# One ring through two stages, and tensors of TensorE on 256-byte lines of SBUF

## The chip, the cores and the metric

The kernel runs on one core of a Trainium2 chip. The metric is the time of one execution on the device in microseconds (us); a kernel's time is the median of its runs.

## The reference

One layer of a streaming encoder with 2048 positions of width 1024, 16 meta positions ahead of them, all in float32. Cut to what matters here:

```python
h = rmsnorm(concat(meta, x), norm_mix)
a_lin, a_gate, pb, cb, cc, cx, g_a, g_b, g_c = split(h @ w_in)            # 1024 -> 6144
y_a = silu(layernorm(causal_dwconv(a_lin * sigmoid(a_gate), conv_w) + conv_b)) @ w_conv_out
y_b = grouped(mean over 2, 4, 8, 16 positions - self)(pb) @ pool_w * pool_scale
y_c = (cb * causal_dwconv3(cc * cx)) @ w_sc_out
merged = sigmoid(g_a) * y_a + sigmoid(g_b) * y_b + sigmoid(g_c) * y_c
x = x + merged @ w_out
hf = rmsnorm(x, norm_ffn)                                                # then top 1 of 4 groups,
x = x + sum over the 2 chosen of 32 experts: w * (silu(hf @ w1[e]) * (hf @ w3[e])) @ w2[e]
out = rmsnorm(x, final_norm)
```

## The kernel before

The program has four blocks, one after the other, each ended by a barrier of all five engines (line 201 stands for the first): the mixer, `project_and_route`, the experts, and `finish`.

Each matrix product in float32 is made of three products of float32r halves: a value is split in a high half (a cast) and a low half (value minus high), and `three_products` (L158 to L160) adds high by high, high by low and low by high into one PSUM bank. Each of the three is a weight load of 128 columns and a matmul of 512 columns, in a few places of 264.

**The mixer** takes four chunks of 512 positions. A chunk is 60 units of weights, of 512 KB each in most cases, in a fixed order: 8 units of branch A, 12 of branch C, then for each of four groups g one of the pool branch, four gates and two of small output products, 8 gates of A, and 4 units for A's output. Unit n goes through slot n % 4 of a ring: SyncE (SP) loads `raw` once GpSimd (POOL) has finished unit n - 4, ScalarE (ACT) casts it into `w_hi` (`split`, L329) once TensorE (PE) has used unit n - 4, and POOL subtracts into `w_lo` (L462). PE multiplies 24 matmuls a unit against `h_hi` and `h_lo`, whose rows k have 528 columns (16 of context, 512 of the chunk). VectorE (DVE) does nearly all the rest: the 31 taps of the convolution (`taps`, L503), the sums of the pool branch, which end in `d_hi` and `d_lo` (L596, L600), the layer norm that ends in `sa_hi` and `sa_lo`, and the gated sums into `m`. PE's small product with `d_hi` waits for `d_ready`. After the last output product of a chunk DVE adds into `m` (L652, L655), ACT stores `m` to `merged` in DRAM (L349, 2 MB), and after the last chunk it waits for that store to land before the block ends.

**`project_and_route`** takes 16 tiles of 128 positions. Its first steps: SP loads the first tile of `merged` (L965) and then six of eight rows of `w_out` through the two halves of `wo_raw` (two were loaded at the program's start), ACT casts each (L1078), DVE subtracts (L1194, `wo_split`), ACT and POOL split the tile (`m_hi` L1050, `m_lo` L1001). PE takes tile 0 row by row as `wo_lo` becomes ready, then tiles 1 to 15 whole, 48 matmuls each. Ahead of its split of tile 1, POOL makes some constants (L1020 to L1029), fills `table` in DRAM by four DMAs (L1033) and waits until these have landed. ACT issues five DMAs of constants (L1081 to L1085) after its last cast of `w_out`.

**The experts** run 50 blocks of 128 assignments, at least one for each of 32 experts. A block is 24 matmuls up (`w13`, with the tokens `xg_hi`, `xg_lo` as the stationary side), 8 transposes of the next block, and 12 matmuls down (`wd`, with `hid_hi`, `hid_lo` stationary). A new expert's 3 MB of weights are split by ACT and DVE while the block ahead runs.

Where the operands of TensorE begin in SBUF, as bytes past a multiple of 256, in the program before:

| product | stationary | moving |
|---|---|---|
| projections of h, row k | `w_hi`, `w_lo`: 128 | `h_hi`, `h_lo`: 64, 128, 192, 0 and again, as k goes from 0 to 7 |
| A's and C's output, pool | `w_hi`, `w_lo`: 128 | `sa`, `sc`, `d`: 128 |
| `project_and_route` | `m_hi`, `m_lo`: 0 | `wo_hi`, `wo_lo`: 0 |
| experts, up | `xg_hi`, `xg_lo`: 96 | `w13`: 0 |
| experts, down | `hid_hi`, `hid_lo`: 128 | `wd`: 0 |

## Time and profile before

| | |
|---|---|
| median of 3 runs | 2199.12 us (2197.05 to 2200.94) |
| the profiled execution, its own time | 2203.71 us |
| its span in the trace | 2202.0 us |
| mixer, from first to last matmul | about 1313 us, to 1323 |
| from the mixer's last matmul to tile 1 of `project_and_route` | 42.0 us |
| tiles 1 to 15 | 213 us |
| experts | about 507 us |

The page tells for each engine how long it was busy; a group of instructions has a count, a mean duration, and the idle time ahead of it with what ended it. A matmul's duration in the trace overlaps the next one's, so its pace is read from start to start in the timeline.

### The profile page before, as it was taken

The numbers are of one execution on the slowest core, as the hardware profiler recorded it, in microseconds if no ns is written. First come the engines' busy times: TensorE is split into PE (matmuls) and PEld (weight loads), VectorE is DVE, ScalarE is ACT, GpSimd is POOL, SyncE is SP. The second block draws the span as 40 slices with busy tenths as digits, with TensorE's granted clock in tenths as the row PEclk, the third lists the DMA queues.
The fourth block names the chain that finished last, engine by engine and source line by source line (L and its number), as shares of the span: only waits on it lengthen the run. The fifth ranks groups of instructions, "written<-read, shape, count | busy, mean of one in ns | idle before, by whom it ended". The sixth has DMA issues, their size and how long they took to land. (4 is left out here: it accounts for less than half of the span.)

```text
span 2202.0 us, 30085 instructions
## 1 busy us (share of the span) xinstructions
PE 2024.7 (92%) x9598; PEld 1669.5 (76%) x9599; DVE 1552.8 (71%) x2146; ACT 807.3 (37%) x1110; POOL 1013.3 (46%) x678
## 2 busy tenths in 40 slices
PE   6999999999999999999999995999749999999970
PEld 6998888878788877888877883888637877777760
...
GB/s 213 96 79 101 95 89 172 96 85 95 89 104 164 96 85 95 98 96 125 92 94 87 101 39 194 144 147 228 125 143 214 218 203 286 265 214 330 289 173 322
DMA packets 364636, 329.36 MB, mean 150 GB/s; under 512 B 22676, under 2 KB 330032, under 8 KB 364544
## 3 DMA queue, kind: packets, MB, share of 16 engines
...
q8 instruction: 58, 0.95, 0.2%
...
HBM read 286.34 MB, written 62.16 MB: 158 GB/s over the span
## 5 line engine op out<-in xcount | busy, mean ns | idle before, releaser
L462 POOL TENSOR_TENSOR w_lo<-raw,w_hi 128x1024 fp32r<-128x1024 f32 (+1 forms) x240 | 629.1, 2622 | 674.8 <-ACT w_hi L329 674.8
L158 PE MATMUL ps_mix<-h_hi,w_hi 128*128 128x512 f32 (+1 forms) x1696 | 636.4, 375 | 3.0 <-DVE h_lo L485 1.6
L159 PE MATMUL ps_mix<-h_lo,w_hi 128*128 128x512 f32 (+1 forms) x1696 | 636.1, 375 | 0.0
L160 PE MATMUL ps_mix<-h_hi,w_lo 128*128 128x512 f32 (+1 forms) x1696 | 633.6, 374 | 0.0
L503 DVE SCALAR_TENSOR_TENSOR acc<-u,conv_taps,acc 128x512 f32<-128x512 f32 x480 | 541.2, 1168 | 1.3
L158 PEld LDWEIGHTS ps_mix<-h_hi,w_hi 128*128 128x128 f32 x1696 | 320.0, 189 | 66.9 <-issue 3.7
L159 PEld LDWEIGHTS ps_mix<-h_lo,w_hi 128*128 128x128 f32 x1696 | 319.7, 188 | 61.2 <-issue 1.9
L160 PEld LDWEIGHTS ps_mix<-h_hi,w_lo 128*128 128x128 f32 x1696 | 320.2, 189 | 58.4
L329 ACT CAST w_hi<-raw 128x1024 fp32r<-128x1024 f32 (+1 forms) x240 | 241.0, 1005 | 242.1 <-PE ps_mix L160 242.0
L158 PE MATMUL ps_moe<-w_hi,xg_hi 128*128 128x512 f32 x392 | 163.5, 417 | 22.2 <-DVE xg_lo L1595 14.9
L1542 DVE TENSOR_TENSOR w_lo<-w_raw,w_hi 128x1024 fp32r<-128x1024 f32 x128 | 151.1, 1222 | 41.4 <-ACT w_hi L1487 40.5
L159 PE MATMUL ps_moe<-w_lo,xg_hi 128*128 128x512 f32 x392 | 159.1, 406 | 0.0
L160 PE MATMUL ps_moe<-w_hi,xg_lo 128*128 128x512 f32 x392 | 158.6, 405 | 0.0
L1433 POOL DMA_INDIRECT x<-y_sb,y_place x54 | 94.2, 1745 | 96.7 <-issue 38.9
L158 PE MATMUL ps_out<-wo_hi,m_hi 128*128 128x512 f32 x256 | 106.5, 416 | 26.8 <-POOL m_lo L1001 23.3
L1487 ACT CAST w_hi<-w_raw 128x1024 fp32r<-128x1024 f32 x128 | 124.3, 1044 | 2.0 <-DMA w_raw<-in_w 2.0
L158 PEld LDWEIGHTS ps_moe<-w_hi,xg_hi 128*128 128x128 f32 x392 | 76.1, 194 | 44.4 <-DVE xg_lo L1595 14.9
L1001 POOL TENSOR_TENSOR m_lo<-m_raw,m_hi 128x1024 fp32r<-128x1024 f32 x16 | 38.1, 2380 | 153.1 <-ACT m_hi L1050 153.1
L160 PE MATMUL ps_out<-wo_hi,m_lo 128*128 128x512 f32 x256 | 101.8, 398 | 0.0
L159 PE MATMUL ps_out<-wo_lo,m_hi 128*128 128x512 f32 x256 | 101.8, 397 | 0.0
L160 PEld LDWEIGHTS ps_moe<-w_hi,xg_lo 128*128 128x128 f32 x392 | 76.2, 194 | 18.6
L159 PEld LDWEIGHTS ps_moe<-w_lo,xg_hi 128*128 128x128 f32 x392 | 76.2, 194 | 16.3
...
## 6 DMA issues: line engine op xcount, KB each, us to landing
raw<-in_w_in SPq DMA_DIRECT2D x192, 512.0 KB, 3.8
w_raw<-in_w SPq DMA_DIRECT2D x128, 512.0 KB, 7.0
...
```

The lines of the kernel that those rows point to most:

```text
L158: pe.matmul(out, w_hi, x_hi, start=start, stop=False)
L159: pe.matmul(out, w_hi, x_lo, start=False, stop=False)
L160: return pe.matmul(out, w_lo, x_hi, start=False, stop=stop)
L329: act.copy(w_hi[s][:, 0:ks, :], raw[s][:, 0:ks, :]).then_inc(hi_made, 1)
L462: pool.tensor_tensor(w_lo[s][:, 0:ks, :], raw[s][:, 0:ks, :], w_hi[s][:, 0:ks, :].bitcast(F32), ALU.subtract).then_inc(lo_made, 1)
L503: dve.scalar_tensor_tensor(out=acc[:, i, :], in0=src, scalar=conv_taps[:, k, i:i + 1], in1=acc[:, i, :], op0=ALU.mult, op1=ALU.add).then_i ...
L1001: pool.tensor_tensor(m_lo[s % 2][:, :, :], m_raw[s % 4][:, :, :], m_hi[s % 2][:, :, :].bitcast(F32), ALU.subtract).then_inc(m_lo_done, 1)
L1433: pool.indirect_dma_start(out=x2, out_offset=bass.IndirectOffsetOnAxis(ap=place[i][:, 0:1], axis=0), in_=y_sb[:, i, :], in_offset=None, bo ...
L1487: act.copy(w13_hi[p][:, k, :], w13_raw[p][:, k, :]).then_inc(w13_hi_done[p], 1)
L1542: dve.tensor_tensor(w13_lo[p][:, k, :], w13_raw[p][:, k, :], w13_hi[p][:, k, :].bitcast(F32), ALU.subtract).then_inc(w13_split[p], 1)
```

## The change

The ring of the mixer runs on into the next stage. Units 240 to 249 are added behind the last chunk's: 240 to 243 and 245 to 248 are the eight rows of `w_out`, 244 and 249 are tiles 0 and 1 of `merged`. The mixer splits units up to 246, the next block the two last rows of `w_out`, and tile 1 in its usual place. The halves of `w_out` stand where `rows`, `h_hi`, `h_lo`, `u` and `v` stood, so rows 0 to 5 of it are written once the last gate of A has been computed. POOL instead of DVE subtracts for `w_out`. `wo_raw` and its loads at the start are gone. ACT no longer waits for the last store of `merged`; SP waits for it in the next block, ahead of the load of tile 2.

The placement: a class `Top` puts `raw`, two of the four slots of `w_hi` and `w_lo`, `rows`, `h_hi`, `h_lo`, `u` and `v` at the top of SBUF at fixed addresses, and `on_line` fills up to the next multiple of 256 bytes ahead of other tensors. A row of `h_hi` and `h_lo` has 64 + 512 columns, the context in the last 16 of the 64. With this the stationary and moving operands of all rows of the table above begin at 0, but for the products of chunk 0 with 264 columns (moving 192 and 224, before 64 k and 32 + 64 k). Number and order of TensorE's instructions stay.

```diff
...
+LINE = 256
+
+H0 = LINE // 4
+HW = H0 + TC
...
+def on_line(nc, ctx, name):
+
+    short = -((nc.sbuf_base + 31) // 32 * 32) % LINE
+    if short:
+        ctx.enter_context(nc.sbuf_tensor(f"short_of_{name}", [P, short // 4], F32))
...
+WO_UNIT = [240, 241, 242, 243, 245, 246, 247, 248]
+FIRST_UNIT, SECOND_UNIT, BY_MIXER, ALL_UNITS = 244, 249, 247, 250
...
+        slot = 4 * D
+        rows, h, u, v = 4 * slot, 4 * KD * HW, 4 * KC * (UC + TC), 4 * KC * W
+        self.at = (nc.sbuf_top - (rows + 2 * h + u + v + 2 * RING * slot)) // LINE * LINE
+        self.raw = [at_top(f"raw{i}", i * slot, [P, KD, P]) for i in range(RING)]
+        self.hi, self.lo = ([at_top(f"w_{name}{i}", (RING + first + i) * slot, [P, KD, P], F32R) for i in range(2)]
+                            for name, first in (("hi", 0), ("lo", 2)))
+        at = 2 * RING * slot
+        self.rows = at_top("rows", at, [P, 4, D])
+        self.h_hi = at_top("h_hi", at + rows, [P, KD, HW], F32R)
+        self.h_lo = at_top("h_lo", at + rows + h, [P, KD, HW], F32R)
+        self.u = at_top("u", at + rows + 2 * h, [P, KC, UC + TC])
+        self.v = at_top("v", at + rows + 2 * h + u, [P, KC, W])
+        self.wo_hi, self.wo_lo = ([at_top(f"wo_{name}{k}", at + (2 * k + q) * slot, [P, D], F32R) for k in range(KD)]
+                                  for q, name in enumerate(("hi", "lo")))
...
     def load(self, sp, n):
+        if n in WO_UNIT:
+            sp.dma_start(self.raw[n % RING][:, :, :].rearrange("p k n -> p (k n)"),
+                         self.w_out[:, WO_UNIT.index(n), :]).then_inc(self.raw_loaded[n % RING], 16)
+            return
+        if n in (FIRST_UNIT, SECOND_UNIT):
+            t = (FIRST_UNIT, SECOND_UNIT).index(n)
+            sp.dma_start(self.raw[n % RING][:, :, :], self.merged[:, :, t * P:(t + 1) * P]).then_inc(self.raw_loaded[n % RING], 16)
...
-        h_hi, h_lo = sb("h_hi", [P, KD, W], F32R), sb("h_lo", [P, KD, W], F32R)
...
-            for k in range(2):
-                sp.dma_start(wo_raw[:, k, :], w_out.rearrange("a (k p) n -> p (a k) n", p=P)[:, k, :]).then_inc(wo_loaded[k], 16)
-            for n in range(RING, CH * UNITS):
+            for n in range(RING, ALL_UNITS):
                 sp.wait_ge(lo_made, n - RING + 1)
+                if n == FIRST_UNIT:
+                    sp.wait_ge(merged_stored, 16)
...
-                if n >= CH * UNITS:
-                    return
                 s = n % RING
                 act.wait_ge(raw_loaded[s], loaded(n))
+                if n in WO_UNIT:
+
+                    act.wait_ge(turned, CH * 8)
+                    act.wait_ge(tile_done, tile_ga(CH - 1, KD - 1))
+                    act.copy(top.wo_hi[WO_UNIT.index(n)][:, :], raw[s][:, :, :].rearrange("p k n -> p (k n)")).then_inc(hi_made, 1)
+                    return
                 if n >= RING:
-                    act.wait_ge(tile_done, unit_done(n - RING))
+                    act.wait_ge(tile_done, unit_done(n - (2 * RING if n == FIRST_UNIT else RING)))
...
+            for n in range(CH * UNITS + RING, BY_MIXER):
+                split(n)
             store_merged(CH - 1)
-            act.wait_ge(merged_stored, CH * 16)
...
+            for n in range(CH * UNITS, BY_MIXER):
+                s = n % RING
+                pool.wait_ge(hi_made, n + 1)
+                if n == FIRST_UNIT:
+                    pool.tensor_tensor(w_lo[s][:, :, :], raw[s][:, :, :], w_hi[s][:, :, :].bitcast(F32),
+                                       ALU.subtract).then_inc(lo_made, 1)
+                else:
+                    k = WO_UNIT.index(n)
+                    pool.tensor_tensor(top.wo_lo[k][:, :], raw[s][:, :, :].rearrange("p k n -> p (k n)"),
+                                       top.wo_hi[k][:, :].bitcast(F32), ALU.subtract).then_inc(lo_made, 1)
...
-                group(out, hi, lo, range(KD), h_hi[:, :, N_META:W], h_lo[:, :, N_META:W]).then_inc(tile_done, 1)
+                group(out, hi, lo, range(KD), h_hi[:, :, H0:HW], h_lo[:, :, H0:HW]).then_inc(tile_done, 1)
...
-                at = slice(q * WH, (q + 1) * WH)
+                at = slice(H0 - N_META + q * WH, H0 - N_META + (q + 1) * WH)
...
+                if not (isinstance(g, int) and g * 4 + s < 2):
+                    sp.dma_start(m_raw[i][:, :, :], merged_v[:, :, bass.ds(g * 4 * P + s * P, P)]).then_inc(m_loaded[i], 16)
...
-            for k in range(2, KD):
-                sp.wait_ge(wo_split, k - 1)
-                sp.dma_start(wo_raw[:, k % 2, :], wo_v[:, k, :]).then_inc(wo_loaded[k % 2], 16)
             load(0, 1)
+            sp.wait_ge(top.merged_stored, CH * 16)
...
-            split(0, 0)
+            pool.sem_inc(m_lo_done, 1)
+            for n in range(BY_MIXER, SECOND_UNIT):
+                k = WO_UNIT.index(n)
+                pool.wait_ge(hi_made, n + 1)
+                pool.tensor_tensor(wo_lo[k][:, :], m_raw[n % RING][:, :, :].rearrange("p k n -> p (k n)"),
+                                   wo_hi[k][:, :].bitcast(F32), ALU.subtract).then_inc(lo_made, 1)
...
-            for k in range(KD):
-                act.wait_ge(wo_loaded[k % 2], (k // 2 + 1) * 16)
-                act.copy(wo_hi[:, k, :], wo_raw[:, k % 2, :]).then_inc(wo_hi_done, 1)
-                if k == 1:
-                    split(0, 0)
+            act.sem_inc(m_hi_done, 1)
+            for n in range(BY_MIXER, SECOND_UNIT):
+                act.wait_ge(raw_loaded[n % RING], loaded(n))
+                act.copy(wo_hi[WO_UNIT.index(n)][:, :], m_raw[n % RING][:, :, :].rearrange("p k n -> p (k n)")).then_inc(hi_made, 1)
...
-                dve.wait_ge(wo_hi_done, k + 1)
-                dve.tensor_tensor(wo_lo[:, k, :], wo_raw[:, k % 2, :], wo_hi[:, k, :].bitcast(F32),
-                                  ALU.subtract).then_inc(wo_split, 1)
...
-                        pe.wait_ge(wo_split, k + 1)
+                        pe.wait_ge(lo_made, WO_UNIT[k] + 1)
...
```

Two engines' programs at the end of the mixer and the start of the next block. POOL before (`raw` here and below is the ring; L201 is the barrier, L1001 the split of a tile of `merged`):

```order
L201 UNCONDITIONAL_BRANCH
L996 UNCONDITIONAL_BRANCH [waits barrier_Pool_Activation_PE_DVE_SP_gather]
L1001 TENSOR_TENSOR m_lo<-m_raw,m_hi 128x1024 [waits m_hi_done]
L1020 IOTA no_one 128x512
L1021 IOTA iota_i 128x32
L1023 IOTA assigned 128x2 x2
L1024 MEMSET ones 128x128
L1025 MEMSET msum 128x64
L1026 MEMSET record 128x16
L1029 AFFINE_SELECT before<-ones 128x128 [waits made]
L1033 DMA table<-no_one 32x512 x4
L1001 TENSOR_TENSOR m_lo<-m_raw,m_hi 128x1024 [waits m_hi_done,scattered1,scattered0]
```

POOL with the change (L530 are rows of `w_out`, L526 is tile 0, L256 the barrier, the first L1072 tile 1):

```order
L530 TENSOR_TENSOR wo_lo_70<-raw_49,wo_hi_62 128x1024 [waits hi_made]
L530 TENSOR_TENSOR wo_lo_71<-raw_50,wo_hi_63 128x1024 [waits hi_made]
L530 TENSOR_TENSOR wo_lo_72<-raw_51,wo_hi_64 128x1024 [waits hi_made]
L530 TENSOR_TENSOR wo_lo_73<-raw_52,wo_hi_65 128x1024 [waits hi_made]
L526 TENSOR_TENSOR w_lo_55<-raw_49,w_hi_53 128x1024 [waits hi_made]
L530 TENSOR_TENSOR wo_lo_74<-raw_50,wo_hi_66 128x1024 [waits hi_made]
L530 TENSOR_TENSOR wo_lo_75<-raw_51,wo_hi_67 128x1024 [waits hi_made]
L256 UNCONDITIONAL_BRANCH
L1067 UNCONDITIONAL_BRANCH [waits barrier_Pool_Activation_PE_DVE_SP_gather]
```

and behind the barrier (the names ending in 76 and 77 are the last two rows of `w_out`):

```order
L1094 TENSOR_TENSOR wo_lo_76<-raw_52,wo_hi_68 128x1024 [waits hi_made]
L1094 TENSOR_TENSOR wo_lo_77<-raw_49,wo_hi_69 128x1024 [waits hi_made]
L1096 IOTA no_one 128x512
L1097 IOTA iota_i 128x32
L1099 IOTA assigned 128x2 x2
L1100 MEMSET ones 128x128
L1101 MEMSET msum 128x64
L1102 MEMSET record 128x16
L1105 AFFINE_SELECT before<-ones 128x128 [waits made]
L1109 DMA table<-no_one 32x512 x4
L1072 TENSOR_TENSOR w_lo_56<-raw_50,w_hi_54 128x1024 [waits m_hi_done,scattered1,scattered0]
```

Six rows of `w_out` and tile 0 have moved ahead of the barrier, two rows stand behind it in tile 0's old place, and the split of tile 1 still waits for the fill of `table`.

ACT before, from the mixer's last cast on:

```order
L329 CAST w_hi<-raw 128x1024 [waits tile_done,raw_loaded3]
L349 DMA merged<-m 128x8x512 [waits merged_ready]
L201 UNCONDITIONAL_BRANCH [waits merged_stored]
L1043 UNCONDITIONAL_BRANCH [waits barrier_Pool_Activation_PE_DVE_SP_release]
L1078 CAST wo_hi<-wo_raw 128x1024 [waits wo_loaded0]
L1078 CAST wo_hi<-wo_raw 128x1024 [waits wo_loaded1]
L1050 CAST m_hi<-m_raw 128x1024 [waits m_loaded0]
L1078 CAST wo_hi<-wo_raw 128x1024 [waits wo_loaded0]
L1078 CAST wo_hi<-wo_raw 128x1024 [waits wo_loaded1]
```

ACT with the change:

```order
L381 CAST wo_hi_62<-raw_49 128x1024 [waits tile_done,turned,raw_loaded0]
L381 CAST wo_hi_63<-raw_50 128x1024 [waits tile_done,turned,raw_loaded1]
L381 CAST wo_hi_64<-raw_51 128x1024 [waits tile_done,turned,raw_loaded2]
L381 CAST wo_hi_65<-raw_52 128x1024 [waits tile_done,turned,raw_loaded3]
L386 CAST w_hi_53<-raw_49 128x1024 [waits tile_done,raw_loaded0]
L381 CAST wo_hi_66<-raw_50 128x1024 [waits tile_done,turned,raw_loaded1]
L381 CAST wo_hi_67<-raw_51 128x1024 [waits tile_done,turned,raw_loaded2]
L406 DMA merged<-m 128x8x512 [waits merged_ready]
L256 UNCONDITIONAL_BRANCH
L1119 UNCONDITIONAL_BRANCH [waits barrier_Pool_Activation_PE_DVE_SP_release]
L1157 CAST wo_hi_68<-raw_52 128x1024 [waits raw_loaded3]
L1157 CAST wo_hi_69<-raw_49 128x1024 [waits raw_loaded0]
```

The casts of six rows and of tile 0 now stand ahead of the last store of `merged`, and no wait for `merged_stored` stands ahead of the barrier.

## Rows read from the trace of the kernel before

**Rows 1.** The page's busy time of the engines: us, share of the span, count.
```profile
PE 2024.7 (92%) x9598; PEld 1669.5 (76%) x9599; DVE 1552.8 (71%) x2146; ACT 807.3 (37%) x1110; POOL 1013.3 (46%) x678
```
**Rows 2.** Two stages: us, busy (x count) by engine, clock, DMA share, GB/s.
```profile
1323.00:1365.00 42.00, 15.16 (x51) 10.72 (x49) 11.26 (x12) 10.36 (x10) 8.92 (x14) 0.73 0.67 223
...
1630.00:2137.00 507.00, 482.63 (x2254) 388.39 (x2254) 366.87 (x432) 311.80 (x429) 278.11 (x344) 0.98 0.80 244
```
**Rows 3.** Timeline of PE in chunk 1, branch A: start, duration, instruction.
```profile
371.83 0.39 PE L159 MATMUL ps_mix<-h_lo,w_hi 128*128 128x512 f32 x1
...
382.95 0.40 PE L159 MATMUL ps_mix<-h_lo,w_hi 128*128 128x512 f32 x1
```
**Rows 4.** Timeline of PE, output products of A in the last chunk.
```profile
1302.05 0.40 PE L158 MATMUL ps_mix<-sa_hi,w_hi 128*128 128x512 f32 x1
...
1322.48 0.39 PE L158 MATMUL ps_mix<-sa_hi,w_hi 128*128 128x512 f32 x1
```
**Rows 5.** Timeline of PE in the project_and_route stage.
```profile
1399.79 0.39 PE L158 MATMUL ps_out<-wo_hi,m_hi 128*128 128x512 f32 x1
...
1402.96 0.39 PE L160 MATMUL ps_out<-wo_hi,m_lo 128*128 128x512 f32 x1
```
**Rows 6.** Timeline of PE in one block of the experts, up and down.
```profile
1779.19 0.48 PE L158 MATMUL ps_moe<-w_hi,xg_hi 128*128 128x512 f32 x1
...
1779.98 0.39 PE L158 MATMUL ps_moe<-w_hi,xg_hi 128*128 128x512 f32 x1
...
1784.67 0.39 PE L160 MATMUL ps_moe<-w_hi,xg_lo 128*128 128x512 f32 x1
...
1786.00 0.39 PE L159 MATMUL ps_moe<-wd_lo,hid_hi 128*128 128x512 f32 x1
...
1788.32 0.40 PE L160 MATMUL ps_moe<-wd_hi,hid_lo 128*128 128x512 f32 x1
...
1788.70 0.48 PE L158 MATMUL ps_moe<-w_hi,xg_hi 128*128 128x512 f32 x1
```
**Rows 7.** PE by group and shape: count, busy us, mean ns.
```profile
L159 PE MATMUL ps_mix<-h_lo,w_hi 128*128 128x512 f32 x1376 | 544.6, 396 | 0.0
```
**Rows 8.** Three more stretches, columns as in rows 2.
```profile
367.00:482.60 115.60, 115.60 (x501) 93.80 (x499) 115.10 (x115) 27.34 (x33) 55.62 (x21) 1.00 0.41 127
1303.00:1323.00 20.00, 20.00 (x90) 16.50 (x88) 9.99 (x14) 0.08 (x1) 2.40 (x1) 1.00 0.00 1
1997.00:2042.00 45.00, 40.83 (x185) 32.25 (x185) 39.79 (x45) 34.87 (x47) 24.96 (x30) 0.96 1.01 323
```
**Rows 9.** Timeline of DVE ahead of the first d_lo of chunk 1.
```profile
478.16 0.75 DVE L503 SCALAR_TENSOR_TENSOR acc<-u,conv_taps,acc 128x512 f32<-128x512 f32 x1
...
479.42 2.91 DVE L503 SCALAR_TENSOR_TENSOR acc<-u,conv_taps,acc 128x512 f32<-128x512 f32 x1
```
**Rows 10.** Timeline of PE where it waits for d.
```profile
484.03 0.47 PE L158 MATMUL ps_mix<-d_hi,w_hi 128*128 128x512 f32 x1 [1.06 <-issue]
...
554.52 0.47 PE L158 MATMUL ps_mix<-d_hi,w_hi 128*128 128x512 f32 x1 [0.85 <-issue]
```
**Rows 11.** Timeline of all engines from the mixer's end to tile 1.
```profile
1324.88 0.38 ACTq L349 DMA_DIRECT2D merged<-m  x1
1332.49 1.99 ACT L1078 CAST wo_hi<-wo_raw 128x1024 fp32r<-128x1024 f32 x2 [29.41 <-PEq L201]
...
1337.83 2.34 POOL L1001 TENSOR_TENSOR m_lo<-m_raw,m_hi 128x1024 fp32r<-128x1024 f32 x1 [32.27 <-ACT m_hi L1050]
...
1340.23 0.79 PE L158 MATMUL ps_out<-wo_hi,m_hi 128*128 128x512 f32 x1 [16.91 <-POOL m_lo L1001]
...
1342.21 2.28 POOL L1033 DMA_DIRECT2D table<-no_one  x4
```
**Rows 12.** The same timeline, the first matmul of tile 1.
```profile
1364.93 0.80 PE L158 MATMUL ps_out<-wo_hi,m_hi 128*128 128x512 f32 x1 [6.44 <-POOL m_lo L1001]
```
**Rows 13.** DMA issues: KB each, median us from issue to landing.
```profile
table<-no_one POOLq DMA_DIRECT2D x4, 64.0 KB, 4.3
```

More of the change, by code:

```diff
@@ L160, in three_products, with __init__, at_top, below @@
     return pe.matmul(out, w_lo, x_hi, start=False, stop=stop)
+class Top:
+    def __init__(self, nc, ctx):
+        def at_top(name, at, shape, dt=F32):
+            return nc.alloc_sbuf_tensor_at(name, shape, dt, offset=self.at + at)
+        slot = 4 * D
[12 more added lines that the diff above has]
+                                  for q, name in enumerate(("hi", "lo")))
+        self.raw_loaded = [ctx.enter_context(nc.semaphore(f"raw_loaded{i}")) for i in range(RING)]
+        self.hi_made, self.lo_made, self.merged_stored = [
+            ctx.enter_context(nc.semaphore(name)) for name in ("hi_made", "lo_made", "merged_stored")]
+    def below(self, nc):
+        assert nc.sbuf_base <= self.at
 class MixWeights:
-    def __init__(self, nc, ctx, w_in, w_conv_out, pool_w, w_sc_out):
-        self.raw = [ctx.enter_context(nc.sbuf_tensor(f"raw{i}", [P, KD, P], F32)) for i in range(RING)]
-        self.raw_loaded = [ctx.enter_context(nc.semaphore(f"raw_loaded{i}")) for i in range(RING)]
+    def __init__(self, top, w_in, w_conv_out, pool_w, w_sc_out, w_out, merged):
+        self.raw, self.raw_loaded = top.raw, top.raw_loaded
+        self.w_out = w_out.rearrange("a (k p) n -> p (a k) n", p=P)
+        self.merged = merged.rearrange("j p t -> p j t")
         self.w_in, self.conv_out, self.sc_out = [w.rearrange("a (k p) n -> p (a k) n", p=P)
@@ L193, in load, with mixer @@
         sp.dma_start(raw[:, :, :], self.w_in[:, :, first:first + P]).then_inc(done, 16)
-def mixer(nc, ident, x, meta, norm_mix, conv_w, conv_b, conv_ln_g, conv_ln_b, pool_scale, sc_w, w_out, wo_raw,
-          wo_loaded, weights, merged):
-    raw, raw_loaded = weights.raw, weights.raw_loaded
+def mixer(nc, ident, x, meta, norm_mix, conv_w, conv_b, conv_ln_g, conv_ln_b, pool_scale, sc_w, top, weights, merged):
+    raw, raw_loaded, hi_made, lo_made, merged_stored = top.raw, top.raw_loaded, top.hi_made, top.lo_made, top.merged_stored
+    h_hi, h_lo, u, v, rows = top.h_hi, top.h_lo, top.u, top.v, top.rows
     ctx = ExitStack()
@@ L877, in load, with project_and_route @@
                          ).then_inc(self.w13_loaded[slot][part], 16)
-def project_and_route(nc, ctx, ident, x, merged, w_out, norm_ffn, w_group, b_group, w_router, b_router,
-                      x2, hf, table, weights, wo_raw, wo_loaded):
+def project_and_route(nc, ctx, ident, x, merged, norm_ffn, w_group, b_group, w_router, b_router,
+                      x2, hf, table, weights, top):
     rec_all = ctx.enter_context(nc.sbuf_tensor("rec_all", [P, NT, REC], F32))
@@ L924, in project_and_route @@
         ps = inner.enter_context(nc.psum_tensor("ps_out", [P, 8, 512], F32))
+        top.below(nc)
         m_loaded = [sem(f"m_loaded{i}") for i in range(4)]
@@ L1047, in split @@
                 act.wait_ge(m_loaded[s % 4], g * 16 + (s // 4 + 1) * 16)
+                if isinstance(g, int) and g * 4 + s == 1:
+                    act.wait_ge(raw_loaded[SECOND_UNIT % RING], loaded(SECOND_UNIT))
                 if s >= 2:
@@ L1190, in step @@
                     choose(g, s - 2)
-            for k in range(KD):
-                dve.wait_ge(wo_hi_done, k + 1)
-                dve.tensor_tensor(wo_lo[:, k, :], wo_raw[:, k % 2, :], wo_hi[:, k, :].bitcast(F32),
-                                  ALU.subtract).then_inc(wo_split, 1)
             dve.wait_ge(made, 3)
@@ L1750, in build @@
         ident = kept.enter_context(nc.sbuf_tensor("ident", [P, P], F32))
-        wo_raw = kept.enter_context(nc.sbuf_tensor("wo_raw", [P, 2, D], F32))
-        wo_loaded = [kept.enter_context(nc.semaphore(f"wo_loaded{i}")) for i in range(2)]
-        with ExitStack() as stage:
-            mix = MixWeights(nc, stage, w_in, w_conv_out, pool_w, w_sc_out)
-            mixer(nc, ident, x, meta, norm_mix, conv_w, conv_b, conv_ln_g, conv_ln_b, pool_scale, sc_w, w_out,
-                  wo_raw, wo_loaded, mix, merged)
+        top = Top(nc, kept)
+        mixer(nc, ident, x, meta, norm_mix, conv_w, conv_b, conv_ln_g, conv_ln_b, pool_scale, sc_w, top,
+              MixWeights(top, w_in, w_conv_out, pool_w, w_sc_out, w_out, merged), merged)
         weights = ExpertWeights(nc, kept, w1, w3, w2)
-        rec_all, counts = project_and_route(nc, kept, ident, x, merged, w_out, norm_ffn, w_group, b_group,
-                                            w_router, b_router, x2, hf, table, weights, wo_raw, wo_loaded)
+        rec_all, counts = project_and_route(nc, kept, ident, x, merged, norm_ffn, w_group, b_group,
+                                            w_router, b_router, x2, hf, table, weights, top)
         experts(nc, ident, rec_all, counts, hf, table, weights, wts, x2)
```

53 lines of the change are left out of this document (29 added, 24 removed).

## The prediction

> **What bounds the kernel now.** I read the page's busy times first [rows 1]: PE is busy for 92% of the span, so anything it waits for or is slow at is on the path, unless another engine stands behind it. Then the stretches by stage, to see where the other 8% lie [rows 2]: in the 42 us between the mixer's last matmul and tile 1 of the next stage PE works 15 us, and in the experts 24 of 507 us are idle. The mixer itself is full [rows 8]: in 115.6 us of it PE never stops.
>
> So the second question is how fast PE runs where it runs. The timeline gives the time from one matmul's start to another's; all of these have 512 columns, and the granted clock is 1.00 around rows 3 and 4 [rows 8] and 0.98 over the experts [rows 2], so PE's clock doesn't make the differences. The reader should divide:
> - projections, 48 intervals: 382.95 - 371.83 = 11.12 us, 231.7 ns each [rows 3];
> - A's output, 90 intervals: 20.43 us, 227.0 ns [rows 4];
> - merged by w_out, 14 intervals: 3.17 us, 226.4 ns [rows 5];
> - experts up, 20 intervals from 1779.98 to 1784.67: 234.5 ns; down, 10 intervals from 1786.00 to 1788.32: 232.0 ns [rows 6].
>
> Set beside the table of places in SBUF: where stationary and moving side stand at the same distance from a line and keep it (128 and 128, or 0 and 0) the pace is 226 to 227; where they differ (64 k against 128, 96 against 0, 128 against 0) it is 232 to 234.5. The traffic of the DMAs doesn't sort them: it is 0.00 of the engines' time around rows 4 but 0.41 around rows 3 [rows 8], and the whole experts stage has 0.80 [rows 2]. That last sentence speaks a little for traffic as the cause too, so the sorting by address is a reading of five points and no more.
>
> **The hand-over, part by part.** T0 is the start of the mixer's last matmul, 1322.93 (two intervals after the last of [rows 4]). Before: ACT issues the store of merged at T0 + 1.95 and the next block begins at T0 + 9.6; then tile 0 is loaded, cast and subtracted (POOL, 2.34 us), PE starts at T0 + 17.3 [rows 11]; its tile 0 waits for the rows of w_out, and tile 1 starts at 1364.93, T0 + 42.0, after 6.4 us of waiting for POOL [rows 12].
>
> After: nothing but DVE's last addition and the issue of the store (0.38 us) stands ahead of the barrier. For the barrier itself no row stands alone; I put 0.4 us, between 0 and 1. So the block begins at T0 + 2.7, and tile 0 with rows 0 to 5 of w_out is ready then: PE starts about 14 us earlier. Its 48 matmuls take 48 x 0.227 = 10.9 us. PE has been idle, and in the 42 us before the granted clock averaged 0.73 [rows 2], so part of tile 0 will run at the lower clock; tile 0's first matmul then took 0.79 us where others take 0.39 [rows 5, 11]; 6 us of it would cost 3 us and PE is through at T0 + 14 to 17. This cost is hidden, because POOL is later. Behind the barrier POOL waits for ACT's cast (1.0), subtracts two rows of w_out (2 x 2.4, as its one subtraction in the tail took [rows 8]), makes constants (2.0, from 1337.83 + 2.34 to 1342.21), issues four DMAs (the last of them 1.8 after the first, [rows 11]), waits 4.3 for the landing [rows 13], and splits tile 1 (2.34): 1.0 + 4.8 + 2.0 + 6.1 + 2.4 = 16.3. Tile 1 starts at T0 + 19.0. ACT issues five DMAs of constants ahead of its cast for tile 1. At the 0.38 us of the store's issue they are nothing; even at 1.8 us each they would be over by T0 + 14 and the cast still ahead of POOL, so it isn't late. SP holds the load of tile 2 until the store has landed, some T0 + 9; PE needs that tile at T0 + 30.
>
> What is added in the mixer's tail: seven casts and seven subtractions while PE does A's output. In 20 us there POOL had one subtraction of 2.40 us and DVE was busy for 9.99 [rows 8]. That one is POOL's last old unit and begins the stretch; seven more take 16.8 us, from about 1305.6 to 1322.4, ahead of DVE's end. DVE's tap takes 0.75 us alone and 2.91 where it finds POOL at work [rows 9], so the two share something. If DVE's additions and POOL's subtractions take turns, a POOL step is 2.4 + 0.7 = 3.1, seven are 21.7, and POOL ends at 1327.3, 1.7 us later than the block would otherwise begin. The Trainium skill (SBUF — State Buffer, "SBUF: two separate sides") says that a DVE operation with two SBUF inputs and a GpSimd operation that reads SBUF exclude each other for a whole instruction. By that rule the turns are certain and the 1.7 us are paid; rows 9 agree with it. I take 1.5 of the 1.7: tile 1 at T0 + 20.5. **Gain 42.0 - 20.5 = 21.5 us**, between 13 (rival C) and 23.
>
> The two loads of w_out at the program's start go, 1 MB behind the ring's first loads. Before T0 nothing of PE waited for them: nothing, either way, within 1 us.
>
> **The places in SBUF.** There are 1376 projections of each of three kinds, 4128 of 512 columns [rows 7]: 172 units of 24, 28 in chunk 0 and 48 in each other. If each falls from 231.7 to 226.7, the middle of rows 4 and 5, a unit gives 0.12 us. Not all of it arrives. From 367 to 482.6 DVE is busy for 115.10 of 115.60 us [rows 8]: it doesn't wait for PE once, and at the end PE waits for its d (1.06 us, [rows 10]). In that stretch PE does 21 units; a faster PE only waits longer there. In group 2 PE waits again (0.85, [rows 10]), and what it does in between is two units against a fixed row of DVE's steps. The same in chunks 2 and 3; in chunk 0 only the second of the two is there. So 3 x (48 - 23) + 26 = 101 units give: 101 x 24 x 5.0 ns = **12.1 us**; 71 units x 0.12 = 8.5 us go into these waits. The bounds are 0 and 20.6.
>
> The 960 projections of 264 columns keep mixed offsets: no row shows what theirs do, 0, within 1.5 us. The products of sa, sc and w_out stand alike before and after: 0.
>
> In the experts the pace could fall by 7.8 ns in 24 matmuls and 5.3 ns in 12, 0.25 us a block. A block that waits for nothing takes 1788.70 - 1779.19 = 9.51 us [rows 6]. Where new experts follow each other it is 45.0 / 4 = 11.25, with DVE busy 39.8 of 45 and the DMA engines all of it [rows 8]; there PE's pace buys nothing. 49 blocks of 9.51 are 466 of the 507 us [rows 2]; the other 41, at 1.74 a block, make 24 blocks of the slow kind, and 25 of PE's own: 6.2 us. Some is given back when a quicker block leaves the next weights less time. I take **4 us**, between 0 and 12.
>
> **The sum**: 21.5 + 12.1 + 4 = 37.6. Against the profiled execution, 2203.7 - 37.6 = 2166.1; that execution is 4.6 us above the median of the runs, so for the median 2199.1 - 37.6 = 2161.5.
>
> **The rivals.**
> A. The places do nothing; the pace differs for another reason (what DVE, POOL and the DMAs do meanwhile). For it: the experts, with the most traffic, are slowest [rows 2, 6]. Against: 227.0 and 226.4 come from a quiet and from a busy stage. Time: 2199.1 - 21.5 = 2177.6. The Trainium skill stands on this side: the same page and section say that PE never waits on anyone in SBUF, and TensorE: Matmul & The Clock Gate, "Back-to-back issue gap", gives N/2.4 + 2.5, some 216 ns, whatever the address. By that rule none of rows 3 to 6 should differ; they do, so the trace doesn't agree as it stands.
> B. DVE's stretch shrinks with PE's, because its long taps are those that POOL blocks and POOL goes by PE's pace. Then the mixer keeps all 20.6: 2153.0. Against: the subtractions in it stay the same number.
> C. In the tail DVE waits a full subtraction for each addition: 0.7 + 2.4 + 0.7 = 3.8 a product in place of 2.72, eight times, 8.6 us, and PE with it since its banks come free by DVE. Gain 13 in place of 21.5: 2170.
> D. Slower: with every operand at 0, both of PE's reads and the writes of ACT, POOL and DVE meet in the same part of SBUF, and the pace gets worse. It would hit 4128 matmuls and 49 x 36 of the experts, 5.9 us for each ns over 232; it outweighs the hand-over, by over 4.4 us, from 236.4 ns on. At 238: 2199.1 - 21.5 + 35.4 = 2213. Against: rows 5 have both at 0 and the best pace.
>
> **How the numbers follow.** The forecast has 0.57, A 0.18, B 0.10, C 0.10, D 0.03, the rest 0.02. The forecast's own range is 2153 to 2170; A must be in the range and B only in part, so 2150 to 2178. A measurement of this kernel tells about 0.2%, 4.4 us. All but D and half of the rest end below that: faster 0.95, same 0.02, slower 0.03.
>
> **What would show it.** The hand-over: PE's idle time at the mixer's end near 3 us in place of 16.9, and tile 1 about 20.5 us after the last product of sa, waiting for POOL behind the fill of table. The pace: 48 intervals in chunk 1 in 10.9 us in place of 11.1, up in the experts 227 in place of 234.5. The waits for d at group 0 of chunks 1 to 3 longer, by 21 x 0.12 = 2.5 us, from 1.1 to 3.6; if they stay, B holds. If the pace stays at 232, A. The prediction is wrong above all if the equal-distance reading fails: I have no row of a projection at 0 with a stationary side at 0.

## The result

The changed kernel takes 2173.4 us (median of four runs, 2169.4 to 2173.5) against 2200.0 before: ratio 0.9871, interval 0.9854 to 0.9888, 26.6 us. I had forecast 37.6. Its profiled execution has a span of 2171.6, before 2202.0. The page after:

```profile
span 2171.6 us, 30097 instructions
...
PE 1996.3 (92%) x9598; PEld 1666.8 (77%) x9599; DVE 1547.3 (71%) x2138; ACT 806.8 (37%) x1110; POOL 1028.9 (47%) x686
```

PE has the same 9598 instructions as in [rows 1] and is busy for 28.4 us less. Where the 30.4 us of span come from, by starts of matmuls (before, after):

| piece | before | after | saved | forecast |
|---|---|---|---|---|
| start to the mixer's last matmul | 1322.9 | 1320.7 | 2.2 | 12.1 |
| from there to tile 1 of project_and_route | 42.0 | 19.0 | 23.0 | 21.5 |
| tile 1 to the experts' first product | 265.3 | 266.1 | -0.8 | 0 |
| experts, first product to last | 511.3 | 503.4 | 7.9 | 4 |
| the rest | 60.5 | 62.4 | -1.9 | 0 |

These are one execution of each kernel. The one of before was some 4 us above its median, and two more executions with the mixer of after (experiments 4 and 7) reached its last matmul at 1319.5 and 1318.3, so there it kept 3.5 and 4.6.

The same stretches by engine (the hand-over; the experts; DVE's stretch ahead of the first d of chunk 1; the mixer's tail), columns as in [rows 2]:

```profile
1321.00:1340.00 19.00, 11.58 (x50) 9.23 (x50) 2.59 (x4) 3.04 (x3) 12.68 (x16) 1.00 0.87 273
1605.80:2109.20 503.40, 477.61 (x2266) 388.83 (x2266) 366.63 (x431) 311.49 (x429) 283.18 (x346) 0.98 0.81 246
363.00:481.20 118.20, 113.23 (x500) 93.46 (x498) 117.70 (x116) 28.33 (x35) 53.96 (x22) 0.99 0.42 129
1301.00:1321.00 20.00, 20.00 (x89) 16.30 (x87) 14.17 (x14) 7.05 (x7) 20.00 (x8) 1.00 0.59 183
```

**The pace came.** The group of [rows 7], then 48 intervals of the timeline in chunk 1:

```profile
L174 PE MATMUL ps_mix<-h_lo,w_hi 128*128 128x512 f32 x1376 | 535.4, 389 | 0.0
```
```profile
366.13 0.39 PE L174 MATMUL ps_mix<-h_lo,w_hi 128*128 128x512 f32 x1
...
377.01 0.39 PE L174 MATMUL ps_mix<-h_lo,w_hi 128*128 128x512 f32 x1
```

10.88 us for 48, 226.7 ns each, where [rows 3] gave 231.7. Over the whole mixer, from start to start, projections fell from 231.7 to 226.8 on the mean, up in the experts from 234.3 to 228.8. The 4128 products alone are worth 20.2 us. The mixer kept 2.2 of it.

**The waits took it.** The first d of chunk 1 in the timeline of PE, which answers to [rows 10]:

```profile
475.62 0.39 PE L174 MATMUL ps_mix<-h_lo,w_hi 128*128 128x512 f32 x1
481.41 0.76 PE L173 MATMUL ps_mix<-d_hi,w_hi 128*128 128x512 f32 x1 [5.18 <-issue]
481.97 0.63 PE L174 MATMUL ps_mix<-d_lo,w_hi 128*128 128x512 f32 x1
482.40 0.63 PE L175 MATMUL ps_mix<-d_hi,w_lo 128*128 128x512 f32 x1
```

PE is idle for 5.18 us where it was 1.06, and behind the wait a matmul takes 0.63 us, from start to start 0.43: the lower of its two clocks, 1.2 GHz. The granted clock of that place, in the wait and behind it:

```profile
476.00:481.40 5.40, 0.23 (x2) 0.02 (x1) 5.40 (x9) 1.21 (x2) 1.61 (x1) 0.85 0.44 127
481.50:488.50 7.00, 7.00 (x21) 5.53 (x22) 7.00 (x11) 0.91 (x1) 0.00 (x0) 0.64 0.07 22
```

The clock falls 1.6 us before the wait ends and stands at its lower level for 6.8 us, 5.2 of them behind the wait. Chunks 2 and 3 have the same (from 800.5 and 1125.0 us): start to start 5.56 and 5.56 us in place of 1.37 and 1.37, and 6.8 us at the lower level each time. The mixer of before has no such place behind its waits for d.

**The hand-over**, timeline without PE's rows but its two first, answering to [rows 11, 12]; the mixer's last matmul T0 is at 1320.68:

```profile
1321.90 1.64 DVE L723 TENSOR_TENSOR m<-m,tmp 128x512 f32<-128x512 f32 x1
1323.58 0.38 ACTq L406 DMA_DIRECT2D merged<-m  x1
...
1324.92 4.33 ACTq L1159 DMA_DIRECT2D w_log<-in_w_router  x1
...
1325.58 4.76 POOL L1094 TENSOR_TENSOR wo_lo<-raw,wo_hi 128x1024 fp32r<-128x1024 f32 x2 [2.59 <-ACT wo_hi L1157]
1329.28 5.56 ACTq L1160 DMA_DIRECT2D b_log<-in_b_group  x1
...
1331.72 2.29 POOL L1109 DMA_DIRECT2D table<-no_one  x4
...
1336.03 1.04 ACT L1128 CAST w_hi<-raw 128x1024 fp32r<-128x1024 f32 x1 [9.57 <-issue]
1337.26 2.34 POOL L1072 TENSOR_TENSOR w_lo<-raw,w_hi 128x1024 fp32r<-128x1024 f32 x1 [3.25 <-ACT w_hi L1128]
```
```profile
1324.57 0.47 PE L173 MATMUL ps_out<-wo_hi,w_hi 128*128 128x512 f32 x1 [3.50 <-PEq L256]
1339.65 0.59 PE L173 MATMUL ps_out<-wo_hi,w_hi 128*128 128x512 f32 x1 [3.92 <-POOL w_lo L1072]
```

PE is idle for 3.50 us in place of 16.91, and tile 1 comes at T0 + 19.0. But in this execution POOL waits for ACT's cast, not for the fill of table: ACT was held for 4.33 and 5.56 us in the issue of two DMAs of constants, of 128 and 2 KB.

### The profile page after: what moved, and what is told of

Read it like the earlier page. It is cut to its first block and busy times, and to the rows that moved or that the text cites. A ratio compares the mean times of both kernels' runs of the same rounds, so it can differ in the third digit from the quotient of the medians.

```text
span 2171.6 us, 30097 instructions
## 1 busy us (share of the span) xinstructions
PE 1996.3 (92%) x9598; PEld 1666.8 (77%) x9599; DVE 1547.3 (71%) x2138; ACT 806.8 (37%) x1110; POOL 1028.9 (47%) x686
## 5 line engine op out<-in xcount | busy, mean ns | idle before, releaser
L520 POOL TENSOR_TENSOR w_lo<-raw,w_hi 128x1024 fp32r<-128x1024 f32 (+1 forms) x240 | 619.4, 2582 | 682.4 <-ACT w_hi L386 682.4
L174 PE MATMUL ps_mix<-h_lo,w_hi 128*128 128x512 f32 (+1 forms) x1696 | 627.0, 370 | 0.0
L175 PE MATMUL ps_mix<-h_hi,w_lo 128*128 128x512 f32 (+1 forms) x1696 | 626.9, 370 | 0.0
L571 DVE SCALAR_TENSOR_TENSOR acc<-u,conv_taps,acc 128x512 f32<-128x512 f32 x480 | 527.0, 1138 | 1.3
L173 PE MATMUL ps_out<-wo_hi,w_hi 128*128 128x512 f32 x256 | 104.7, 409 | 7.4 <-POOL w_lo L1072 3.9
L175 PE MATMUL ps_out<-wo_hi,w_lo 128*128 128x512 f32 x256 | 100.9, 394 | 0.0
L174 PE MATMUL ps_out<-wo_lo,w_hi 128*128 128x512 f32 x256 | 100.4, 392 | 0.0
L1072 POOL TENSOR_TENSOR w_lo<-raw,w_hi 128x1024 fp32r<-128x1024 f32 x15 | 35.8, 2384 | 105.8 <-ACT w_hi L1128 105.8
```

The lines of the kernel that those rows point to most:

```text
L173: pe.matmul(out, w_hi, x_hi, start=start, stop=False)
L174: pe.matmul(out, w_hi, x_lo, start=False, stop=False)
L175: return pe.matmul(out, w_lo, x_hi, start=False, stop=stop)
L520: pool.tensor_tensor(w_lo[s][:, 0:ks, :], raw[s][:, 0:ks, :], w_hi[s][:, 0:ks, :].bitcast(F32), ALU.subtract).then_inc(lo_made, 1)
L571: dve.scalar_tensor_tensor(out=acc[:, i, :], in0=src, scalar=conv_taps[:, k, i:i + 1], in1=acc[:, i, :], op0=ALU.mult, op1=ALU.add).then_i ...
L1072: pool.tensor_tensor(m_lo[s % 2][:, :, :], m_raw[s % 4][:, :, :], m_hi[s % 2][:, :, :].bitcast(F32), ALU.subtract).then_inc(m_lo_done, 1)
```

## The experiments

**1. The places alone.** The kernel before with on_line, rows of h of 64 + 512 columns, and nothing of the ring.

```diff
+            if dt == F32R or shape[-1] == TC:
+                on_line(nc, ctx, name)
-        h_hi, h_lo = sb("h_hi", [P, KD, W], F32R), sb("h_lo", [P, KD, W], F32R)
+        h_hi, h_lo = sb("h_hi", [P, KD, HW], F32R), sb("h_lo", [P, KD, HW], F32R)
```

> The kernel before with nothing of the ring's change: w_hi, w_lo, sa, sc, d and the experts' xg and hid halves begin at 0 past a 256-byte line, rows of h's halves have 64 + 512 columns. Theory P (places set the pace, but in chunks 1 to 3 the time saved ahead of group 0's d goes into PE's wait for d, and the longer wait costs clock): projections at 226.8 ns in place of 231.7, waits of about 5.6 us start to start at group 0 of chunks 1 to 3 with some us at the lower clock behind each, the mixer only 2 us shorter, the experts 6: 2192. Rival N (the slow growth of the waits has to do with the ring's change): waits near 3.9 us and no lower clock, 2182. Rival A (places do nothing): 2200.

Measured: 2197.8 us, ratio 0.9994 (0.9982 to 1.0007). The pace is 226.8 and the time doesn't move. PE's row for the first d:

```profile
481.66 0.76 PE L168 MATMUL ps_mix<-d_hi,w_hi 128*128 128x512 f32 x1 [5.19 <-issue]
```

Rival N of the expectation falls. The waits are there with their low clock, without the ring. So both belong to the places, and half of the change is worth nothing by itself. Theory P had the waits and the mixer right (1.8 us shorter) but missed the total, 2192, by 6 us: the 6 us that it gave to the experts aren't in the median.

**2. The ring alone.** The kernel after with its tensors about where they were: w, sa, sc, d and the halves of w_out 128 bytes behind a line, rows of h at 192, 0, 64 and 128 in turn, xg at 96.

```diff
-        self.at = (nc.sbuf_top - (rows + 2 * h + u + v + 2 * RING * slot)) // LINE * LINE
+        self.at = (nc.sbuf_top - (rows + 2 * h + u + v + 2 * RING * slot)) // LINE * LINE - OFF
-H0 = LINE // 4
+H0 = 16
```

> The changed kernel with its ring, but places as before: w, sa, sc, d and w_out's halves at 128, rows of h with 528 columns at 192, 0, 64 and 128 in turn, the experts' xg at 96 and hid at 128. Theory P: projections at about 232 ns, waits at group 0 of 1.4 us as before, no lower clock in the mixer, and the whole hand-over gain of 23 us: 2177. If the ring's tail costs the mixer something, less.

Measured: 2175.3 us, 0.9896 (0.9875 to 0.9917): the whole result within its interval. Projections 231.9 ns, mixer's end 1323.2, tile 1 18.2 us after it, no low clock in the mixer, and PE's wait as before:

```profile
484.59 0.47 PE L174 MATMUL ps_mix<-d_hi,w_hi 128*128 128x512 f32 x1 [0.98 <-issue]
```

**3. Take eight taps out of DVE's stretch.** If DVE's row of steps ahead of the first d is the bound, less of it frees PE. The taps go behind the d's of groups 0 to 2, where DVE has time.

```diff
-                    taps(3)
+                    taps(1 if ch else 3)
-                        taps(12 - 3 - g)
+                        taps(12 - 3 - g + ((4, 2, 2)[g] if ch else 0))
```

> The changed kernel, with eight of DVE's taps moved in chunks 1 to 3 from ahead of group 0's d to behind it (four in group 0, two each in groups 1 and 2). A tap that nothing blocks takes 0.66 us of DVE, so d comes 5.3 us sooner. Theory P: the wait of 5.6 us start to start at group 0 falls to about 1 us, the granted clock stays up, and 3 x (4.3 + 2.2) = 19 us come back: 2154. Rival (DVE has no room behind it either, the wait moves to groups 1 to 3 or to the layer norm): less than 8 us, over 2165.

Measured: 2152.7 us, 0.9788 (0.9766 to 0.9811), 20.7 us below the kernel after. The mixer ends at 1298.1, DVE's stretch takes 110.4 us in place of 118.6, and PE doesn't wait for the d of group 0:

```profile
476.36 0.39 PE L175 MATMUL ps_mix<-h_hi,w_lo 128*128 128x512 f32 x1
476.59 0.39 PE L173 MATMUL ps_mix<-d_hi,w_hi 128*128 128x512 f32 x1
```

**4. The fill of table first.** By the prediction POOL's chain, with table's landing at its end, holds tile 1. Here the constants and the fill stand ahead of POOL's last two subtractions of w_out.

```diff
-            for n in range(BY_MIXER, SECOND_UNIT):
-                k = WO_UNIT.index(n)
-                pool.wait_ge(hi_made, n + 1)
...
+            for n in range(BY_MIXER, SECOND_UNIT):
+                k = WO_UNIT.index(n)
+                pool.wait_ge(hi_made, n + 1)
```

> The changed kernel, with POOL's constants and the four DMAs that fill the table ahead of its subtractions for the last two rows of w_out, not behind. Theory: tile 1 waits only for this queue of POOL's; the landing then runs beside the subtractions, tile 1 starts 4 us sooner and PE's wait of 4.3 us there all but goes: 2170. Rival (the last rows of w_out come too late for tile 0 of PE, which waits in place of tile 1): no gain, 2173.

Measured: 2173.4 us, 0.9887 (0.9866 to 0.9909), and tile 1 at T0 + 19.3: no gain. The theory missed; the rival had the time right but not the cause, since PE's tile 0 didn't wait for rows of w_out and tile 1 still waited. POOL was ready earlier and waited longer for ACT:

```profile
1323.70 4.69 ACTq L1158 DMA_DIRECT2D w_log<-in_w_router  x1
1328.42 5.62 ACTq L1159 DMA_DIRECT2D b_log<-in_b_group  x1
...
1336.34 2.35 POOL L1072 TENSOR_TENSOR w_lo<-raw,w_hi 128x1024 fp32r<-128x1024 f32 x1 [4.62 <-ACT w_hi L1127]
```

**5. What the low clock costs.** 18 matmuls whose result is thrown away stand ahead of the wait for the first d in chunks 1 to 3.

```diff
+                        if ch and j == 0:
+                            for _ in range(18):
+                                pe.matmul(ps[:, 7, :], hi[:, 0, :], h_hi[:, 0, H0:HW], start=True, stop=True)
```

> The changed kernel, where PE does 18 matmuls of 512 columns into an unused bank (their result is thrown away) between the gates of group 0 and its wait for d, in chunks 1 to 3. They fill about 4.1 of the 5.3 us that it waits. Theory: d comes when it came, so nothing of the wait is saved, but the granted clock stays up; in the changed kernel some 20 matmuls of 512 columns at each of three places run at 427 ns behind the wait, 10 each without it counted, so about 2.2 us each come back: 2166.5. Rival (the lower clock behind the waits costs nothing, since DVE is late anyway): 2173.

Measured: 2167.1 us, 0.9848 (0.9829 to 0.9868), 6.3 us below the kernel after, 2.1 for each of the three places; the intervals of the two overlap a little, the times of their four runs don't. From the timeline above the price is 2.5: twelve matmuls behind the wait take 5.23 us from start to start (481.41 to 486.64), at the full pace 2.72. In the one trace of this kernel the mixer's last matmul is 8.0 us earlier, at 1312.7, and the hand-over took 2.4 of that back, because there it was the fill of table that came last:

```profile
1331.71 2.34 POOL L1075 TENSOR_TENSOR w_lo<-raw,w_hi 128x1024 fp32r<-128x1024 f32 x1 [5.73 <-DMA table<-no_one]
...
1334.11 0.80 PE L173 MATMUL ps_out<-wo_hi,w_hi 128*128 128x512 f32 x1 [4.75 <-POOL w_lo L1075]
```

The same window as above, now at the full clock:

```profile
481.50:488.50 7.00, 7.00 (x33) 5.79 (x32) 6.97 (x11) 1.05 (x1) 3.31 (x1) 1.00 0.01 2
```

**6. Also unload group 2.** Experiment 3 and fewer taps ahead of the d of group 2.

```diff
-                    fill = 1 if g < 3 else 0
+                    fill = 1 if g < 2 else 0
-                        taps(4)
+                        taps(4 if g < 2 else 9)
```

> The kernel with eight taps moved, and five more of DVE's taps in group 2 of every chunk moved from between the sums that lead to d to behind it. PE's last wait in each chunk, 1.46 us start to start at group 2, should go: 4 x 1.2 = 4.9 us, 2148. Rival (the taps come back in front of the gated sums and PE waits for those): 2152 or more.

Measured: 2147.3 us, 0.9754 (0.9729 to 0.9780). No wait for d is left; the mixer's last matmul is at 1292.5:

```profile
1292.54 0.39 PE L175 MATMUL ps_mix<-sa_hi,w_lo 128*128 128x512 f32 x1
```

**7. ACT's cast first.** Experiment 4, and ACT casts tile 1 ahead of its five DMAs of constants.

```diff
+            split(0, 1)
```

> The kernel with the table's fill first, and ACT's cast of tile 1 ahead of its five DMAs of constants. In the kernel with only the fill first that cast started as late as 15.6 us after the mixer's last matmul, behind a DMA issue of 5.6 us, and POOL and PE waited for it. Theory (two queues held tile 1, POOL's and ACT's, and either alone is enough): PE's wait at tile 1 goes, 4 us less than the changed kernel, 2169. Rival (the cast is not what counts): 2173.

Measured: 2173.8 us, 0.9881 (0.9862 to 0.9900). The median shows nothing, where 2169 was expected. In the trace, which is that of the quickest of the four runs (2168.8), tile 1 comes 17.1 us after the last product (1318.30), and only 0.43 idle:

```profile
1335.40 0.50 PE L173 MATMUL ps_out<-wo_hi,w_hi 128*128 128x512 f32 x1 [0.43 <-POOL w_lo L1072]
```

So the place gives 1.9 us there, PE's own tile 0 is next in line, and that is within what four runs scatter. Whether it is worth anything in the total stays open.

**8, 9, 10. Which places make the pace.** In the kernel after all operands begin at 0 of a line. Three kernels differ from it in where the halves of h and of w begin, at a whole number of lines from row to row: h at 128 and w at 0; h at 64 and w at 0; both at 64. sa, sc, d and w_out's rows stay at 0 in all.

```diff
+H_OFF, W_OFF = 128, 0
-        self.hi, self.lo = ([at_top(f"w_{name}{i}", (RING + first + i) * slot, [P, KD, P], F32R) for i in range(2)]
+        self.hi, self.lo = ([at_top(f"w_{name}{i}", (RING + first + i) * slot + W_OFF, [P, KD, P], F32R) for i in range(2)]
-        self.h_hi = at_top("h_hi", at + rows, [P, KD, HW], F32R)
+        self.h_hi = at_top("h_hi", at + rows + H_OFF, [P, KD, HW], F32R)
```

> The changed kernel with h's halves 128 bytes past a line (all rows, pitch unchanged) and w's halves on it. Theory D (distance between both operands counts): projections at about 232 ns. Theory L (each operand is fine at a multiple of 128): 227. Theory M (the mixed offsets of rows in turn count): 227.

> The kernel after with h's halves 64 bytes behind a 256-byte line (rows of a whole number of lines, as after) and w's halves on a line. Theory E (equal distance decides): distances 64 and 0 differ, so the projections run at some 232 ns a matmul. Theory X (only distances that are odd multiples of 128, or rows whose distance wanders from row to row, cost anything): 227.

> The kernel after with the halves of h and of w both 64 bytes behind a 256-byte line. Theory E (equal distance decides, whatever it is): 227 ns a matmul of the projections. Theory G (operands must begin on a line or on its half): 230 or more. The 264-column matmuls tell nothing by either.

Each timeline has 48 intervals of chunk 1, first h 128 and w 0:

```profile
365.55 0.39 PE L175 MATMUL ps_mix<-h_lo,w_hi 128*128 128x512 f32 x1
...
376.75 0.39 PE L175 MATMUL ps_mix<-h_lo,w_hi 128*128 128x512 f32 x1
```

then h 64 and w 0:

```profile
365.20 0.39 PE L175 MATMUL ps_mix<-h_lo,w_hi 128*128 128x512 f32 x1
...
376.19 0.39 PE L175 MATMUL ps_mix<-h_lo,w_hi 128*128 128x512 f32 x1
```

then both at 64, and of that kernel the last 90 intervals of the mixer, in which sa stands at 0 and w at 64, with that stretch by engine:

```profile
365.07 0.39 PE L175 MATMUL ps_mix<-h_lo,w_hi 128*128 128x512 f32 x1
...
375.95 0.39 PE L175 MATMUL ps_mix<-h_lo,w_hi 128*128 128x512 f32 x1
...
1305.28 0.39 PE L176 MATMUL ps_mix<-sa_hi,w_lo 128*128 128x512 f32 x1
...
1326.28 0.40 PE L176 MATMUL ps_mix<-sa_hi,w_lo 128*128 128x512 f32 x1
```
```profile
1305.28:1326.28 21.00, 21.00 (x92) 16.83 (x90) 11.77 (x14) 7.72 (x8) 20.36 (x8) 1.00 0.58 176
```

| operands' distance from a line | ns a matmul |
|---|---|
| 128 and 0 | 11.20 / 48 = 233.3 |
| 64 and 0 (h, w) | 10.99 / 48 = 229.0 |
| 0 and 64 (sa, w) | 21.00 / 90 = 233.3 |
| 64 and 64 | 10.88 / 48 = 226.7 |
| 0 and 0 (after) | 10.88 / 48 = 226.7 |

Equal distance decides, not the line itself; unequal ones cost 2.3 to 6.6 ns, so theory E had the sign for 64 and 0 but not the size (232). Which side stands further seems to matter too, by two products of different tensors (229.0 and 233.3). Times of single runs: 2181.6, 2181.3 and 2180.5 us. The last has the best pace in the projections, and slow products of sa, sc, d and w_out.

**11. The places' worth once DVE is out of the way.** Experiment 6 with the places of experiment 2.

```diff
-H0 = LINE // 4
+H0 = 16
...
-        self.at = (nc.sbuf_top - (rows + 2 * h + u + v + 2 * RING * slot)) // LINE * LINE
+        self.at = (nc.sbuf_top - (rows + 2 * h + u + v + 2 * RING * slot)) // LINE * LINE - OFF
```

> The kernel after with its tensors at the places before (so projections at some 232 ns a matmul) and with the taps of e6. Theory T (the new places are worth their pace in full once DVE's stretch is out of PE's way): the mixer takes all its 4128 products of 512 columns at 231.7 in place of 226.8 ns, 20.2 us, and a few more in sa, sc and d, so its last matmul comes near 1314 to 1316 in place of 1292.5, the ring's hand-over stays at 18 to 19 us, and the total is near 2169, some 21 us over e6's 2147.3; the waits for d at group 0 are gone. Rival U (the pace is hidden here too, or half of it): within 10 us of e6, under 2158. So the places are worth 0.6 us without the taps' edit (e1) and 21 with it, by T.

Measured: 2171.1 us, 0.9873 (0.9849 to 0.9896), 23.8 over experiment 6, and the mixer's last matmul at 1314.8 against 1292.5. The pace, a first d that doesn't wait, and the last matmul:

```profile
365.61 0.40 PE L175 MATMUL ps_mix<-h_lo,w_hi 128*128 128x512 f32 x1
...
376.73 0.40 PE L175 MATMUL ps_mix<-h_lo,w_hi 128*128 128x512 f32 x1
...
482.14 0.40 PE L174 MATMUL ps_mix<-d_hi,w_hi 128*128 128x512 f32 x1
...
1314.82 0.39 PE L176 MATMUL ps_mix<-sa_hi,w_lo 128*128 128x512 f32 x1
```

The two edits need each other. From the ring alone (2175.3) the places give 1.9 us, the taps 4.2, the two together 28.0.

**12. All that helped, in one.** Experiments 6 and 7 together.

> The kernel after with the three edits together: taps moved (e6), POOL's constants and the fill of table ahead of the last two subtractions of w_out, and ACT's cast for tile 1 ahead of its five DMAs of constants. In e7's trace tile 1 came 17.1 us after the mixer's last matmul in place of 19.0. Theory: these 2 us come on top of e6's 2147.3, so 2145, the last matmul of the mixer at 1292 to 1293 and tile 1 near 1309.5. Rival: the cast's gain is taken back by the wait for the tile behind it, so 2147.

Measured: 2145.1 us, 0.9757 (0.9740 to 0.9774); with experiment 6 the same within their intervals, so theory and rival (2145 and 2147) aren't told apart. Tile 1 comes 17.8 us after the mixer's last matmul at 1292.1. These two are the fastest kernels found, 26 to 28 us below the kernel after.

## Why the prediction came out as it did

**The step that failed is the mixer's 12.1 us**; it gave 2.2. Its first half held: each projection fell by 4.9 ns, the forecast 5.0, and equal distance is the reason (experiments 8 to 10). Rival A is out with that: in the last 90 intervals of the mixer of the kernel with both at 64, the matmuls and the clock are those of the kernel after, traffic and POOL's work nearly so (0.58 for 0.59, 0.97 for 1.00 of the time), and DVE is busy for less (0.56 for 0.71); w moved by 64 bytes, and the pace went from 226.7 to 233.3. D fell too: with all at 0 it is the best pace there is. The Trainium skill (SBUF — State Buffer, "SBUF: two separate sides") has PE never wait on anyone in SBUF, and the prediction let that speak for rival A. What the rows show isn't a wait for another engine: it is PE's own pace, which changes by up to 6.6 ns a matmul with the places of its two operands. What hid the gain was mis-sized in two terms.

- *The wait.* I let each wait for the first d grow by 2.5 us, what a faster PE saves in 21 units, against a stretch of DVE that keeps its length. It grew by 4.1 to 4.2, because the stretch grew. Its first and last steps, before and then after, put it at 117.0 and 118.6 us (1.6 more):

```profile
366.94 0.69 DVE L528 TENSOR_TENSOR u<-u,s_b 128x512 f32<-128x512 f32 x1 [10.34 <-ACT s_b L395]
...
483.25 0.68 DVE L600 TENSOR_TENSOR d_lo<-s_b,d_hi 128x512 fp32r<-128x512 f32 x1
```
```profile
362.73 0.69 DVE L596 TENSOR_TENSOR u<-u,s_b 128x512 f32<-128x512 f32 x1 [10.09 <-ACT s_b L452]
...
480.63 0.68 DVE L668 TENSOR_TENSOR d_lo<-s_b,d_hi 128x512 fp32r<-128x512 f32 x1
```

Of DVE's operations in it 21 lasted over 1.5 us before and 22 after, 59.0 and 61.2 us in sum, and as many subtractions of POOL ran in it, 21 and 22: the faster PE lets one more unit, and one more subtraction, into the stretch. Experiment 2, with the places back, has 21 and 116.9 us. This is a reading of counts; no run holds the number of subtractions fixed, and in two stretches of experiment 4 the 22 subtractions cost only 0.5 us (117.5). All seven waits for d together went from 9.2 to 22.5 us, by 13.3 where I had 8.5. Rival B had the sign wrong: the stretch does hang on PE, but grows with its pace. The prediction refused B with "the subtractions in it stay the same number", and that is what was false.

- *The clock.* In and behind a wait of 5.2 us the granted clock stood at its lower level for 6.8 us, three times; with those of 0.85 to 1.1 us for a d it never did. Experiment 5 prices it at 6.3 us, the timeline at 7.5 (3 x 2.5). I had no term for it, though the mixer's end in the trace of before showed 0.73 around long waits [rows 2].

20.2 us from the projections and, by an estimate from their mean paces, some 1.6 from PE's other products, less 13.3 and 6.3 to 7.5, are 1.0 to 2.2; 2.2 was measured. Experiment 3 settles it from the other side: with 8 us less on DVE the waits at group 0 and the low clock are gone, and 20.7 us come back.

**The hand-over** gave 23.0 for 21.5. Its working is right in parts only. PE starts at T0 + 3.9 (forecast near 3), and table's fill began at T0 + 11.0. In the tail POOL and DVE do take turns: DVE's addition to m went from 0.69 to 1.05 at first and 1.64 at last, POOL's subtraction from 2.40 to 2.80 to 2.85, a step of 2.8 where I had 3.1. POOL was done at 1323.0, so the 1.5 us that I added for it were not paid; without them the sum was T0 + 19.0, which is what came. Rival C is out: in the tail PE is busy for 20.00 of 20.00 us with 226.7 ns a matmul. The rule of the Trainium skill (SBUF — State Buffer, "SBUF: two separate sides"), that such a pair exclude each other for a whole instruction, fits: DVE's addition grows by up to 0.95 us, a part of POOL's 2.8, since it meets an instruction under way.

That the sum agrees is partly luck. I wrote that ACT's cast "isn't late", with issues of 0.38, at worst 1.8 us; they took 4.33 and 5.56. The cast for tile 1 ended at T0 + 16.4, and POOL waited for it. The fill of table, which the prediction named as the last link, landed 3.3 us after its issue (median of the four), the last packet half a microsecond ahead of the cast's end. So taking the fill away alone gave nothing, and experiment 4 missed. The two links are nearly level: in the traces of experiments 2 and 5 and of the kernel with h at 64 and w at 0, POOL waited for the fill, as the prediction has it, and tile 1 came at T0 + 18.2, 21.4 and 21.4. In the kernel before, the same issues stand elsewhere, and one of them was already long (timeline of ACT, kernel before):

```profile
1355.61 4.70 ACTq L1083 DMA_DIRECT2D b_log<-in_b_group  x1
...
1361.31 1.04 ACT L1050 CAST m_hi<-m_raw 128x1024 fp32r<-128x1024 f32 x1 [5.79 <-issue]
```

**The experts** gave 7.9 where I had 4, but this is one execution against one. Taking one execution of each, from first to last product the eleven kernels with xg and the weights on a line took 502.1 to 507.2 us, 504.4 on the mean; the three without took 504.7, 507.4 and 511.3, mean 507.8. That is 3.4 us, with so few and so wide a set that it isn't shown. The medians speak against it. Three pairs differ in the places alone: before and experiment 1, experiment 2 and after, experiments 11 and 6. The medians differ by 1.0, 1.9 and 23.8 us, and the mixer with the hand-over already gives 1.1, 1.8 and 22.6 of that in their traces. This leaves -0.1, 0.1 and 1.2 us for all the rest, an estimate; by the interval of experiment 1 it is at most 2.9. So PE's faster products in the experts (228.8 for 234.3 ns) show in the rows and hardly in the time, and this term of the sum, too, was probably too large. Why stays open.

**The total**: 26.6 measured against 37.6. The mixer is 9.9 short, the experts up to 4 by the medians, the hand-over 1.5 over; what is left lies within the interval of the measurement.
